# A head pair's first three attention sums issued behind its fourth scores

**Profile.** The page is one execution under the profiler, slowest core; times in us unless marked ns, Lnnn a source line. Parts: engine busy times, 40 slices in busy tenths (PEclk is TensorE's granted clock), DMA queues, the critical chain, the costliest instruction groups (busy, mean ns, idle before and its releaser), DMA issues.

```text
span 3882.5 us, 52374 instructions; the slowest of 8 cores (3832.1 to 3882.5 us)
## 1 busy us (share of the span) xinstructions
PE 3062.6 (79%) x14245; PEld 1500.3 (39%) x14499; DVE 971.2 (25%) x2004; ACT 1649.0 (42%) x3150; POOL 1194.6 (31%) x1809
## 2 busy tenths in 40 slices
PE   5556857568877899788997698769877898888789
PEld 5224733224433344333343244334433334343344
DVE  2323123331134201441024403440244102210020
ACT  0323115325444455446664244335543555456521
POOL 1532041364116420263103631453116310131133
PEclk9666558799989899899998999889989899899899
DMA  8678526977445344534345345534453343533434
GB/s 183 128 121 177 133 64 144 207 145 174 149 128 162 116 129 155 163 112 128 118 145 170 108 143 168 190 103 136 157 168 113 118 126 111 186 121 118 165 129 138
DMA packets 298118, 547.95 MB, mean 141 GB/s; under 512 B 60299, under 2 KB 195696, under 8 KB 293360
## 3 DMA queue, kind: packets, MB, share of 16 engines
q1 hardware_dynamic: 240928, 508.77, 42.0%
q0 software_dynamic: 56912, 35.82, 8.0%
HBM read 495.27 MB, written 112.31 MB: 156 GB/s over the span
## 4 chain that ended last, share of the span: by engine, by line
PE 59%; issue 9%; ACT 8%; POOL 7%; DVE 7%; DMA 6%; SPq 1%; DVEq 0%; POOLq 0%; ACTq 0%; another core or an unknown queue 0%
PE ps_g L805 11%; PE ps_g L823 11%; PE ps_g L774 8%; PE ps_g L648 7%; PE ps_o L757 5%; PE ps_sc L746 5%; PE ps_g L524 3%; POOL sb_stat L1461 3%; PE ps_g L789 2%; ACT sb_P L1045 2%; DMA V_s<-sb_vst 2%; DMA K_s<-sb_kst 2%; PE ps_g L559 1%; DVE sb_og L1343 1%; ACT sb_jnk L1027 1%
## 5 line engine op out<-in xcount | busy, mean ns | idle before, releaser
L1045 ACT ACTIVATE sb_P<-ps_sc,sb_rsk 128x512 bf16<-128x512 f32 (+3 forms) x1280 | 727.8, 621 | 662.3 <-PE ps_sc L746 657.4
L774 PE MATMUL ps_g<-sb_R,sb_slot 128*128 128x512 bf16 x1992 | 498.8, 398 | 85.5 <-DVE sb_vst L1271 33.4
L823 PE MATMUL ps_g<-sb_slot,sb_R 128*128 128x512 bf16 x2005 | 510.9, 392 | 2.6 <-issue 0.4
L805 PE MATMUL ps_g<-sb_h2T,sb_slot 128*128 128x512 bf16 x2001 | 472.1, 387 | 12.6 <-ACT sb_P L1045 6.8
L757 PE MATMUL ps_o<-sb_P,sb_VB 128*128 128x512 bf16 (+3 forms) x1234 | 353.6, 359 | 117.4 <-DVE sb_OT L1380 93.7
L746 PE MATMUL ps_sc<-sb_QB,sb_KB 96*128 96x512 bf16 (+4 forms) x1280 | 364.6, 361 | 20.9 <-ACT sb_P L1045 15.7
L1576 POOL TENSOR_TENSOR sb_R<-sb_bt 128x512 bf16<-128x512 f32 x256 | 265.6, 1039 | 369.5 <-ACT sb_bt L1073 364.5
L648 PE MATMUL ps_g<-sb_slot,sb_hT 128*128 128x512 bf16 x1244 | 340.9, 432 | 40.0 <-DVE sb_R L1331 13.9
L774 PEld LDWEIGHTS ps_g<-sb_R,sb_slot 128*128 128x128 bf16 x2048 | 201.4, 101 | 323.7 <-issue 127.9
L1459 POOL TENSOR_SCALAR sb_stat<-sb_stat 128x4 f32<-128x4 f32 (+2 forms) x256 | 60.6, 237 | 802.1 <-ACT sb_jnk L1027 477.7
L1587 POOL TENSOR_TENSOR sb_x<-sb_x,sb_bt 128x512 f32<-128x512 f32 x64 | 80.2, 1268 | 733.3 <-DVE sb_bt L1411 733.1
(11 more groups left out here) (177 smaller groups left out, 3636.2 us busy)
## 6 DMA issues: line engine op xcount, KB each, us to landing
sb_slot<-wt_s SPq DMA_DIRECT2D x500, 512.0 KB, 3.9
sb_x<-x SPq DMA_DIRECT2D x64, 512.0 KB, 10.6
sb_VB<-V_s SPq DMA_DIRECT2D x160, 192.0 KB, 4.2
sb_KB<-K_s SPq DMA_DIRECT2D x160, 128.0 KB, 4.4
wt_s<-mlp_w POOLq DMA_DIRECT2D x32, 512.0 KB, 9.8
out<-sb_x SPq DMA_DIRECT2D x32, 512.0 KB, 2.9
V_s<-sb_vst SPq DMA_DIRECT2D x32, 384.0 KB, 6.1
Q_s<-sb_qst SPq DMA_DIRECT2D x32, 384.0 KB, 3.8
```

The lines of the kernel that those rows point to most:

```text
L774: ins = T.matmul(GB[bank][:, :], lhsT=w[:, kc, 128 * k2:128 * k2 + 128], rhs=src[:, kc, :], start=(kc == 0), stop=(kc == 7))
L805: ins = T.matmul(GB[bank][:, :], lhsT=w[:, kc, 128 * (f % 2):128 * (f % 2) + 128], rhs=h2T[:, kc, :], start=(kc == 0), stop=(kc == 7))
L823: ins = T.matmul(GB[bank][:, :], lhsT=R1[:, f, 128 * tt:128 * tt + 128], rhs=w[:, k, :], start=(f == 0), stop=(f == 31))
L1045: A.activation(out=PB[ab][s % 3][:, 0:w], in_=SC[ab][:, 0:w], func=AF.Exp, scale=rsk[:, b, kt, 2 * p + ab:2 * p + ab + 1]).then_inc(*sig(" ...
```

**Old kernel.**

| what | value |
|---|---|
| time, median of 3 runs | 3890.74 us (3885.01 to 4143.81) |
| the profiled execution | 3883.55 us, span 3882.5 us on the slowest core (core 6) |
| span of the cores | 3832.1 to 3882.5 us |
| TensorE (PE) busy | 3062.6 us, 79% of the span |
| ScalarE (ACT) busy | 1649.0 us, 42% |
| GpSimd (POOL) busy | 1194.6 us, 31% |
| VectorE (DVE) busy | 971.2 us, 25% |
| mean granted TensorE clock, core 6 | 0.875 of full speed |
| chain of waits by engine | PE 59%, issue 9%, ACT 8%, POOL 7%, DVE 7%, DMA 6% |

**Computes.**

```python
sc = jnp.einsum('bhqd,bkhd->bhqk', qi, k).astype(jnp.float32) * scale
...
mask = key_chunk[None, :] <= q_chunk[:, None]
sc = jnp.where(mask[None, None], sc, -jnp.inf)
p = jax.nn.softmax(sc, axis=-1).astype(v.dtype)
return jnp.einsum('bhqk,bkhd->bqhd', p, v)
```

```python
y_a = gla_branch(...)          # gated linear attention, a recurrence over chunks
y_b = mla_branch(...)          # projections, the attention above, output projection
mixed = (gate_a * y_a + gate_b * y_b) @ w_out[l]
x = x + gate1[:, None, :] * mixed
ff = jnp.square(jax.nn.relu(h2 @ mlp_w1[l])) @ mlp_w2[l]
x = x + gate2[:, None, :] * ff
```

**Patch.** Before, turn s issued the sums of step s - 1. Now a table gives each step r of a block its turn: with kt the step's tile within its pair, that is max(r + 1, r - kt + 3). So the first tile's sums stand three turns after its scores instead of one, the second tile's two turns after, and the third's and all later ones one turn after, as before. In the pair's fourth turn the sums of its first three tiles stand in a row, behind that turn's scores. The programs of the other engines, the buffers and the order of units stay the same.

```diff
             def attention(n):
                 S_ = steps_of(n)
+
+                turn_of = {}
+                for s in range(S_):
+                    turn_of.setdefault(max(s + 1, s - step(n, s)[1] + 3), []).append(s)
                 for _ in range(LEAD):
                     yield
                 for s in range(S_ + 2):
...
-                    if 1 <= s <= S_:
-                        p, kt, NK = step(n, s - 1)
+                    for r in turn_of.get(s, ()):
+                        p, kt, NK = step(n, r)
                         i, c0, w = geom(n, kt)
                         slot = kslot(n, p, kt // 4)
                         for ab in range(2):
...
                             pe.wait_ge(*at(f"v{slot}", n, p, kt // 4))
-                            pe.wait_ge(*at("P", n, s - 1, ab))
-                            T.matmul(OB[ab][:, c0:TB], lhsT=VB[slot][:, kt % 4, 64 * ab:64 * ab + 128], rhs=PB[ab][(s - 1) % 3][:, 0:w], start=(kt == 0), stop=(kt == NK - 1)).then_inc(*sig("pe_av", n, s - 1, ab))
+                            pe.wait_ge(*at("P", n, r, ab))
+                            T.matmul(OB[ab][:, c0:TB], lhsT=VB[slot][:, kt % 4, 64 * ab:64 * ab + 128], rhs=PB[ab][r % 3][:, 0:w], start=(kt == 0), stop=(kt == NK - 1)).then_inc(*sig("pe_av", n, r, ab))
                     yield
```

**Outcome.** Run time went down by 3.0%.

The changed kernel takes 0.9699 of the time of the kernel before, with a 95% interval of 0.9668 to 0.9731: it is 3.0% faster.

The account below looks back on a forecast made before the run. TensorE, busy for 79% of the span, was taken to bound the kernel where the change acts. Waits of 114.4 us less 10 and 25 us returning gave 79 us: 3890.7 - 79 = 3812 us, range 3775 to 3862 us.

Parts of the forecast that it names:

- the sum: Whole kernel: 114.4 us of TensorE waits at pair changes, less 10 and 25 us coming back, gives 79 us gained.
- The first term: TensorE at changes of head pair: waits for VectorE to empty ps_o, 93.7 + 20.7 = 114.4 us, nearly all go.
- What came back: TensorE runs ahead to engines no earlier than before, so new waits on ScalarE and VectorE return 10 and 25 us.
- Scores that wait for the exponentials: Scores wait while ScalarE computes the reciprocal ahead of the next exponentials: 15.7 us before, perhaps 10 more.
- Waits on VectorE in the other stages: Query projection and recurrence, already waiting 102.7 and 88.3 us for VectorE, wait another 25 us, an estimate.
- The cover: At a pair change, two turns of scores and other-stage matmuls, 2 x (0.60 + 1.89) = 5.0 us, cover 2.5 us waits.
- The way to slower: Full P buffers and six sums in a row cost 3.5 us at 64 pair changes: near 4000 us; slower by over 2%: 0.03.

**Why the prediction was wrong.**

It was right about the direction and about the wait that goes, but it left out a second effect of that wait, and so was too small in size: 79 us of gain and 3812 us were forecast, with 3775 to 3862 us as the range, and the change gave 3.0%, about 117 us, with executions at 3769 and 3776 us.

**The main cause.** TensorE no longer stands still at a change of head pair until ScalarE and VectorE have emptied the ps_o banks. That idle time fell from 117.4 to 4.0 us. With the changed order kept and only this wait put back, the kernel took 1.008 of the time before: the whole gain was gone. So it is the wait, and not the order of the sums, that made the difference. It acts in two ways: TensorE stood still, and the matmuls behind the waits ran at a lower clock.

**The step that failed: the sum.** It read 114.4 us of waits less 35 us that would come back. The first term was right in size. What the sum left out is that the waits also lowered the clock for the matmuls behind them, worth 45.3 us. On the slowest core of each profiled execution the account is:

| term | forecast | measured |
|---|---|---|
| idle ahead of the sums | -114.4 us | 4.0 - 117.4 = -113.4 us |
| idle that came back elsewhere | +35 us | +51.1 us (-62.3 + 113.4) |
| TensorE busy time | none | 3017.3 - 3062.6 = -45.3 us |
| span | -79 us | -107.6 us |

The missing term and the return that was put too small pull opposite ways, so 16 us of the one were hidden by the other.

The third row of the table shows in the mean granted clock of the cores, 0.879 before and 0.890 after, and in matmuls the change does not touch: the MLP's second matmul went from 392 to 379 ns. At one change of pair in that stage, TensorE was busy for 0.82 of 3.60 us and then ran 3.40 us at a granted clock of 0.50, where four matmuls took 1.87 us instead of 1.03 us. With the change, at the same place, matmuls stand inside the gap and the clock stays at 1.00. Counted over the 64 changes of pair, the clock fell to 0.50 within 3 us of the end of VectorE's second multiplication at 28 to 32 of them before, by core, and at 4 to 9 with the change. With the wait put back in the new order, it fell at 34 to 36, the mean clock fell to 0.878, that matmul rose to 396 ns, and the busy time averaged over the cores rose by 48.9 us. The Trainium skill (TensorE: Matmul & The Clock Gate, Part 1) states that the engine's clock has two rates, 1.2 and 2.4 GHz, and that the gate picks one by how busy the engine has lately been. On the two rates the trace agrees, with granted clocks of 0.50 and 1.00 in neighbouring stretches. On the busy share it agrees in part: the clock fell behind the stretch with 0.82 of 3.60 us busy, and at another change of pair it stayed at 1.00 behind 0.90 of 3.40 us.

**What came back, mis-sized as well.** Scores that wait for the exponentials were to grow by 10 us; they grew from 15.7 to 47.1 us, by 31.4 us. The prediction named the right cause, ScalarE working on the reciprocal first: with two of its three instructions left out, this wait fell to 20.8 us. Waits on VectorE in the other stages were to bring back 25 us. The query projection's wait for sb_qb grew by 9.5 us and the recurrence's wait did not grow (88.3 and 86.9 us); with all other places about 20 us came back outside the scores (51.1 less the 29.2 us by which all idle time ahead of the scores grew, 20.9 to 50.1, is 21.9 us). As means of the eight cores, all waits of TensorE on VectorE other than those for the ps_o banks grew from 513.1 to 533.5 us, by 20.4 us. This term was about right in sum.

**The cover.** Two turns, 5.0 us of work against waits of 2.5 us, was judged enough. It was, and more than needed: with the sums put off by one turn only, 0.5 us of that wait was left, and the executions took 3760.6 and 3774.4 us.

**The way to slower.** The row of six sums behind full P buffers was priced at 3.5 us at each change of pair, and given little chance. ScalarE did wait for the delayed sums, 109.9 us in all on core 0, where it waited 3.8 us before. But that cost TensorE nothing that shows: with the sums put off by one turn, four in a row instead of six, ScalarE's wait was again 3.8 us, and the scores waited 45.4 us, against 47.1 us.

**What to carry to other kernels.**

When a chain over two other engines empties an accumulator between two passes, issue the next pass's first sums late, behind other work that TensorE has in its own order. One turn was enough here, where, at one change of pair, VectorE ended at 1865.27 us and the third turn's scores at 1865.37 us; how the number needed goes with the length of the chain was not tested. Price a wait of TensorE with the matmuls behind it: look at the granted clock in the few microseconds after the wait and add what they lose. Here it was 45 us beside 113 us of waits, though the clock fell at only about half of them. Then look at which in-order engine carries the chain, since its next ordinary task is where part of the wait turns up again.

**What the runs showed of the hardware.**

A wait of 2.54 us, with little work around it, was followed by 3.4 us at half the clock, while gaps of 0.15, 1.29 and 0.20 us, with four of the other stage's matmuls and the scores between them, left the clock at full rate. One such wait does not settle what the clock does: another of 2.26 + 0.24 us in the same kernel, with TensorE busy for 0.90 of 3.40 us, left it at 1.00. Over the 64 changes of pair the difference is plain: the clock fell at 28 to 32 of them with the wait and at 4 to 9 without it. Whether the shorter idle time or the matmuls inside the gap do this was not tested apart. The total shows it too: half-rate time, worked out as 2 x (1 - granted clock) x span from the means of the eight cores, is 2 x 0.1206 x 3860 = 931 us before, 2 x 0.1103 x 3754 = 828 us after and 2 x 0.1218 x 3884 = 946 us with the wait put back. At half rate a busy TensorE loses half of the time, so the 103 us fewer are worth at most 52 us, an estimate from these rows, beside the 46.6 us by which the mean busy time fell. The Trainium skill (TensorE: Matmul & The Clock Gate, "HAM oscillation — how this bites in real kernels") describes waits that recur at every tile and send the clock down each time. This case agrees in part: the wait recurs at each change of pair, but the clock fell at about half of them. With the wait the MLP matmul averaged 392 and 396 ns, without it 379 ns.
